# Prompt attention of a two-layer decoder step: tiles of 128 consecutive tokens in place of tiles by token class

**Profiler page.** The page is one execution under the profiler, slowest core; times in us unless marked ns, Lnnn a source line. Parts: engine busy times, 40 slices in busy tenths (PEclk is TensorE's granted clock), DMA queues, the critical chain, the costliest instruction groups (busy, mean ns, idle before and its releaser), DMA issues.

```text
span 1332.8 us, 26583 instructions
## 1 busy us (share of the span) xinstructions
PE 1225.5 (92%) x10736; PEld 1061.7 (80%) x10736; DVE 598.4 (45%) x1554; ACT 448.9 (34%) x860; POOL 216.8 (16%) x98
## 2 busy tenths in 40 slices
PE   7899997495999999999999899999899999988896
PEld 6788886494997998998888798888689888866656
DVE  5899999878205016135114332500613331174234
ACT  5544565433434233224223132322413322241022
POOL 0000000000331321220221122122122212213100
PEclk9899999698899999999999899999999999999897
DMA  9855669999998798788579479677937957987662
GB/s 391 321 213 198 254 249 308 330 365 349 354 371 297 252 346 310 249 308 310 201 260 360 149 263 359 236 269 277 355 126 256 371 189 269 344 288 295 259 238 87
DMA packets 65923, 373.98 MB, mean 281 GB/s; under 512 B 10240, under 2 KB 12672, under 8 KB 62976
## 3 DMA queue, kind: packets, MB, share of 16 engines
q1 hardware_dynamic: 65792, 372.18, 77.4%
HBM read 354.53 MB, written 192.21 MB: 410 GB/s over the span
## 4 chain that ended last, share of the span: by engine, by line
PE 71%; DVE 12%; issue 7%; DMA 5%; ACT 4%; SPq 1%; POOL 0%; DVEq 0%; ACTq 0%; POOLq 0%
PE pairA L476 10%; PE pairB L476 10%; PE pairA L477 8%; PE pairB L477 7%; DMA ring<-k_tiles 4%; PE pairC L673 4%; PE pairA L486 3%; PE pairA L487 3%; PE pairB L486 3%; PE pairC L518 2%; PE pairB L487 2%; PE pairA L838 2%; PE pairB L838 2%; ACT probs L1065 2%; PE pairC L627 1%
## 5 line engine op out<-in xcount | busy, mean ns | idle before, releaser
L1164 POOL TENSOR_TENSOR w_lo<-landing,w_hi 128x1024 fp32r<-128x1024 f32 x86 | 205.1, 2386 | 687.1 <-ACT w_hi L917 687.1
L917 ACT ACTIVATE w_hi<-landing 128x1024 fp32r<-128x1024 f32 x86 | 90.9, 1057 | 462.1 <-PE pairA L477 200.9
L1506 DVE COPY v_nat<-pairA 128x512 f32<-128x512 f32 x12 | 8.3, 692 | 239.3 <-PE pairA L715 239.3
L476 PE MATMUL pairA<-act_hi,w_hi 128*128 128x320 f32 x312 | 102.7, 329 | 13.2 <-issue 10.1
L476 PE MATMUL pairB<-act_hi,w_hi 128*128 128x320 f32 x312 | 100.5, 322 | 0.0
L476 PE MATMUL pairA<-act_lo,w_hi 128*128 128x320 f32 x312 | 98.9, 317 | 0.0
L476 PE MATMUL pairA<-act_hi,w_lo 128*128 128x320 f32 x312 | 98.7, 316 | 0.0
L476 PE MATMUL pairB<-act_hi,w_lo 128*128 128x320 f32 x312 | 97.3, 312 | 0.0
L476 PE MATMUL pairB<-act_lo,w_hi 128*128 128x320 f32 x312 | 97.3, 312 | 0.0
L477 PE MATMUL pairA<-act_hi,w_hi 128*128 128x256 f32 x312 | 89.1, 286 | 0.0
L477 PE MATMUL pairA<-act_lo,w_hi 128*128 128x256 f32 x312 | 89.0, 285 | 0.0
(11 more groups left out here) (395 smaller groups left out, 3058.3 us busy)
## 6 DMA issues: line engine op xcount, KB each, us to landing
kept<-cache SPq DMA_DIRECT2D x64, 2040.0 KB, 18.1
landing<-w_units SPq DMA_DIRECT2D x120, 512.0 KB, 7.1
ring<-k_tiles SPq DMA_DIRECT2D x104, 512.0 KB, 6.1
ring<-v_tiles SPq DMA_DIRECT2D x104, 512.0 KB, 5.6
kept<-cache SPq DMA_DIRECT2D x16, 2016.0 KB, 18.1
kept<-cache SPq DMA_DIRECT2D x8, 960.0 KB, 8.2
kv_new<-kT SPq DMA_DIRECT2D x24, 288.0 KB, 2.4
kv_new<-vT SPq DMA_DIRECT2D x24, 288.0 KB, 4.0
```

The source lines that it names most:

```text
L476: pe.matmul(tok(s, 0, SPLIT), lhs, x[:, k, 0:SPLIT], start=first, stop=last)
L917: act.activation(w_hi[:, m % 2, :], landing[:, m % LAND, :], ACT.Copy).then_inc(hi_done, 1)
L1164: return pool.tensor_tensor(dst, src, hi.bitcast(F32), ALU.subtract)
```

**Old kernel.**

| | before |
|---|---|
| median of 3 runs | 1338.73 us (1336.42 to 1342.66) |
| profiled execution, own time | 1334.55 us |
| its span in the trace | 1332.8 us |
| mean granted TensorE clock | 0.966 of full speed |
| PE busy | 1225.5 us, 92% |
| DVE / ACT / POOL busy | 598.4 / 448.9 / 216.8 us |
| bytes moved by DMA | 373.98 MB, mean 281 GB/s |

**Computes.**

```python
GROUPS = ((128, 1), (512, 4), (2048, 16))       # (window, stride d)
...
s = jnp.einsum('barhe,bjrhe->bhraj', qs, ks) * scale
s = jnp.where(mask, s, NEG_INF)
m = jnp.max(s, axis=-1, keepdims=True); p = jnp.exp(s - m); l = jnp.sum(p, axis=-1, keepdims=True)
o = jnp.einsum('bhraj,bjrhe->barhe', p / l, vs);  lse = m + jnp.log(l)
...
o = jnp.einsum('btgh,btghe->bthe', softmax(stack(lses)), stack(outs))   # one merge per head slot
y = jnp.einsum('bte,ed->btd', o * jax.nn.silu(z), w_out)
```

**Patch.** A prompt tile b is now 128 consecutive tokens (32 of each class, `IB = 32`), for b = 0 to 3, and both heads are computed side by side.

- **Scores** (L799, L805). Group 0 needs two blocks of 128 keys for a tile, b-1 and b (only its own for b = 0). Groups 1 and 2 are computed class by class: 32 queries of class c are the columns of the matmul and go to output partitions 32c to 32c+31, against the 128 keys of the class. That makes per tile 4 matmuls of 64 x 128 (2 for b = 0) and 16 of 32 output rows x 128. A tile is 512 wide (384 for b = 0), and four tiles are held (`HELD`) where two were.
- **Turn** (L733): 4 transposes per tile and head (3 for b = 0). The copies out (L1113 ACT, L1563 DVE) write a strided layout in which a class is contiguous over all b.
- **Mix**: `mix_near(b)` (L742) for group 0, 4 matmuls (2 for b = 0); `mix_classes` (L750) for groups 1 and 2, 16 matmuls once per chunk. One `gate_out` of 512 columns per chunk (L1569).
- **v_turn** of group 0 (L776): values must lie by consecutive tokens, so four transposes become 16 real matmuls of 32 output rows against the identity.
- **attention_end**: turn 2 and 3, `mix_near` 2 and 3 and `mix_classes` come after unit 0 of the next chunk; at the first chunk of a head group the key tiles of that step stand between the two `mix_near`, and at the tail the seven key tiles.
- **DVE's order**: `hand_over` and `q_fill` of groups 0 and 1 at the end of the chunk, `q_fill` of group 2 between the copy of tile 3's odd head and `gate_out`.
- **Masks**: 128 x 10 x 128, put together from the same input by 24 DMAs of 32 partitions where one DMA loaded 128 x 3072.
- `p_new` and `o_own` lie inside `s_probs`; qT and zT hold the prompt alone.

```diff
+IB = P // NCL
+BW = 4 * P
+KEY_AT = (P, 0, 0, 0)
+HELD = 4
...
-                pe.matmul(S[:, 0:512], qT[rows, 0, own], kT[rows, 0, NS:NT], start=True, stop=True)
-                pe.matmul(S[:, 512:640], qT[rows, 1, own], kT[rows, 1, own], start=True, stop=True)
-                pe.matmul(S[:, 640:768], qT[rows, 2, own], kT[rows, 2, own], start=True, stop=True)
+                for back in range(KEY_AT[b] // P, 2):
+                    for h in range(2):
+                        pe.matmul(S[h][:, back * P:(back + 1) * P], qT[rows[h], 0, b * P:(b + 1) * P],
+                                  block_of(kT[rows[h], 0, NS:NT], b - 1 + back), start=True, stop=True)
+                for g in range(1, NG):
+                    for c in range(NCL):
+                        at = NS + c * P
+                        for h in range(2):
+                            mm = pe.matmul(S[h][c * IB:(c + 1) * IB, (1 + g) * P:(2 + g) * P],
+                                           qT[rows[h], g, b * P + c * IB:b * P + (c + 1) * IB], kT[rows[h], g, at:at + P],
...
+                    for b in range(NCL):
+                        pe.matmul(V[c * IB:(c + 1) * IB, b * P:(b + 1) * P], v[:, c * P + b * IB:c * P + (b + 1) * IB],
+                                  ident[:, :], start=True, stop=True)
...
-            for c in range(6):
-                v = v_nat[:, 0, c, :] if c < 4 else v_nat[:, c - 3, r, :]
-                for h in range(2):
-                    mm = pe.matmul(DD[HD * h:HD * h + HD, 0:P], v[:, HD * h:HD * h + HD],
-                                   probsT[:, h, c * P:(c + 1) * P], start=c == 0, stop=c == 5)
+            for g in range(1, NG):
+                for c in range(NCL):
+                    for h in range(2):
+                        mm = pe.matmul(DD[HD * h:HD * h + HD, c * P:(c + 1) * P], v_nat[:, g, c, HD * h:HD * h + HD],
+                                       probsT[:, h, 1 + g, c, :, :].rearrange("p b i -> p (b i)"),
+                                       start=False, stop=g == NG - 1 and c == NCL - 1, skip_group_check=True)
...
+            turn_probs(chunk, 2)
+            turn_probs(chunk, 3)
+            mix_near(chunk, 2)
+            between()
+            mix_near(chunk, 3)
+            mix_classes(chunk)
...
+                pe.wait_ge(s_max, (hg * 2 + ch) * 8 - 2)
                 unit(N_IN1 + hg * U_HG + m, m % 2, act_hi, act_lo)
...
-            mix(hg * 2 + ch - 1, NCL - 1)
+            attention_end(hg * 2 + ch - 1, (lambda: key_tiles(hg - 1, 0, 0, STEPS[0])) if ch == 0 else
+                          lambda: None)
```

More of the change, by code:

```diff
@@ L615, in _ @@
                         mm.then_inc(proj_done, 1)
-            for i in range(1, 6):
+            for i in (1, 3, 4, 5):
                 pe.wait_ge(consts_in[i], 16)
@@ L741, in turn_probs @@
[L741 to L745, removed]
-                        pe.wait_ge(qkv_out, hg * U_HG + (ch + 1) * U_CH)
[L747 to L752, removed]
+                    elif b == 2:
+                        pe.wait_ge(s_max, chunk * 8 + 4)
+                    elif b == 3:
+                        pe.wait_ge(qkv_out, hg * U_HG + (ch + 1) * U_CH)
@@ L754, in group @@
+                    mm.then_inc(s_done, 1)
                 for ch in range(2):
@@ L760, in group @@
                             pe.wait_ge(v_ready, (hg * 2 + ch) * 6 + i // 2)
+                        if i == 0 and not (first and ch == 0):
+                            pe.wait_ge(s_max, (hg * 2 + ch) * 8 - 2)
                         if not (first and m < 2):
@@ L792, in group @@
                         rows_to_columns(hg - 1, 1)
-                    scores(ch, 2)
-                    if ch and not first:
                         pe.wait_ge(sot_out, hg * 4)
-                    turn_probs(ch, 0)
-                    turn_probs(ch, 1)
+                    turn_probs(hg * 2 + ch, 0)
                     if ch == 0 and first:
@@ L802, in group @@
                     v_turn(ch, 2, DD)
+                    scores(ch, 2)
                     scores(ch, 3)
[L804 to L812, removed]
+                    pe.wait_ge(v_ready, (hg * 2 + ch) * 6 + 6)
+                    mix_near(hg * 2 + ch, 0)
+                    turn_probs(hg * 2 + ch, 1)
+                    mix_near(hg * 2 + ch, 1)
             group(0, True)
@@ L1082, in group @@
                         if i == U_CH - 1:
-                            exp(0)
-                            exp(1)
-                            if ch == 0 and not first:
-                                exp_rows(hg - 1, 1)
+                            for u in range(4):
+                                exp(u)
                         act.wait_ge(proj_done, N_IN1 + hg * U_HG + m + 1)
@@ L1108, in group @@
                             split_hi(N_IN1, hg, U_HG, m + 2)
-                    for r in range(NCL):
-                        probs_out(2 * r)
-                        if r < NCL - 1:
-                            exp(2 * r + 2)
-                            exp(2 * r + 3)
+                    if ch == 0 and not first:
+                        exp_rows(hg - 1, 1)
+                    even_out(chunk, 0)
+                    exp(4)
+                    exp(5)
+                    even_out(chunk, 1)
+                    exp(6)
+                    exp(7)
             group(0, True)
@@ L1540, in group @@
                 for ch in range(2):
                     chunk = hg * 2 + ch
+                    if not (first and ch == 0):
+                        odd_out(chunk - 1, 2)
+                        odd_out(chunk - 1, 3)
+                        if ch == 0:
+                            q_fill(hg - 1, 0, 2)
+                        gate_out(chunk - 1)
                     if first:
```

267 lines of the change are left out of this document (147 added, 120 removed).

**After the run.** The edit saved 3.4% of the run time.

| | before | changed |
|---|---|---|
| median of 4 runs | 1339.18 us | 1293.76 us (1290.59 to 1296.44) |
| ratio, with its 95% interval | | 0.9659 (0.9627 to 0.9691) |
| profiled execution, own time | 1334.55 us | 1294.41 us |
| span / granted clock | 1332.8 us / 0.966 | 1292.6 us / 0.954 |
| PE / DVE / ACT busy | 1225.5 / 598.4 / 448.9 us | 1158.1 / 559.0 / 420.3 us |

The change makes the kernel 3.4% faster. The forecast was 1283, the range 1258 to 1308: the time lies inside, some 11 us worse than the number. In the profiled executions 40.1 us are gone where the sum said 55.5. PE's busy time fell by 67.4 us, so the work that was to go did go; a part came back as idle time of PE (107.3 us of the span before, 134.5 after).

What follows compares the result with a forecast made beforehand. The prediction took PE to bound the kernel, busy 92% of the span. Chunks save 61.5 us, the tail 2; DMA in head group 0 loses 7, the start 1: 55.5 off the 1338.7 us median gives 1283 us, range 1258 to 1308.

Steps and rivals of the forecast that it cites:

- Scores, turns, mix: PE's attention work in a chunk: smaller score tiles save 6.9 us, fewer transposes 2.1, fewer mix matmuls 1.95.
- Values of group 0: PE's value turn in each chunk: 16 matmuls replacing four transposes take 2.15 us, 1.7 lost (0.4 to 3.1).
- rival of strict order: PE matmuls: one for a busy part holds all later ones, values cost 3.5 us, total 1293 us; chance 0.2.
- DMA in head group 0: Key tiles behind head group 0 come at 515 us but are wanted at 508.5: about 7 us lost (0 to 12).
- Waits: PE in the attention stretch: 0.2 us more waiting per chunk, another 1.1 in second chunks of groups 1 to 3.
- One sign: PE's attention stretch after unit 9: about 12 us long if the forecast is right.
- Start: Kernel start: 24 mask DMAs delay the weight load some 6 us; 1 us lost, bounds 1 gained to 6 lost.
- The loop edge: PE's idle 5.3 us at the loop edge stays, costed at nothing; bounds 0 and 2 x 5 us gained.
- The tail: The last chunk, without unit 0 to hide behind: gate at 26.5 us after unit 9, saving 2 us, not 9.
- key tiles and mixes about 7: Part of the tail's estimate: key tiles and mixes before the gate take about 7 us.

Runs made afterwards that it cites:

- e7: The change, with the scores of a tile issued head after head instead of alternating heads: 1332.14 us, ratio 0.9959 to the kernel before.
- e1: The change, with the 50 row copies of the attention stage left out: 1277.95 us, ratio 0.9570 to the kernel before.
- e3: The change, with group 0's value matmuls reordered so that four neighbours go to four different output parts: 1281.05 us, ratio 0.9577 to the kernel before.
- e4: The change, with the five row copies at the end of a loop group's second chunk issued earlier in that chunk: 1324.92 us, ratio 0.9903.
- e5: The change, at the tail alone: last two mix pieces ahead of the seven key tiles, gate ahead of q_fill of group 2: 1286.98 us, ratio 0.9622.
- e9: The change, with PE's loop alone written out three times, so PE has no jump back: 1290.37 us, ratio 0.9632 to the kernel before.
- e2: The kernel before, with the same 50 row copies left out as in e1: 1333.73 us, ratio 0.9966.
- e10: The kernel before, with PE's loop written out so PE has no jump back: 1319.10 us, ratio 0.9845.
- e12: e11, with row copies of a head group's second chunk issued after the next group's first key tiles, the last group's at the tail: 1269.44 us, ratio 0.9511.
- e11: The change with the edits of e3, e5 and e9 together: 1275.84 us, ratio 0.9549 to the kernel before.

**Why the prediction was right in the whole and short by 15 us.**

Reckoned where unit 3 of each chunk starts (the fourth, since they count from 0), the profiled executions part as follows (us, measured against predicted): start +1.0 (+1); chunks of head group 0 -8.7 (-9.1) and -1.6 (-2.1); first chunks of groups 1 to 3 -8.8, -8.9, -8.8 (-9.1 each); second chunks of groups 1 and 2 -2.4 and -3.8 (-8.0 each); tail +1.8 (-2). The sum is -40.2.

- **Scores, turns, mix**: right. A tile took 1.24 us where 1.2 was taken; the turns of a chunk come to some 3.5 us and the mix to 4.0, by the timeline from 812 to 831 us, where 3.45 and 3.9 were taken. That heads side by side carry this term was said with one row, 823.37 of the earlier trace rows; e7 shows how much hangs on it, 38 us.
- **Values of group 0**: 2.39 us for 2.15; right in size, though as the middle of two prices it was a guess and not a mechanism. The rival of strict order, 3.5 us, did not come. The rule that the Trainium skill, "TensorE: Matmul & The Clock Gate", Part 3, states would have given about that price; the 2.39 us speak against it. The rival's time of 1293 agrees with the measured one only by chance, for the difference lies in other terms.
- **DMA in head group 0**: right in place and size: predicted 7 lost, measured 6.0 from unit 0 ahead of the wait to unit 1 behind it (that stretch grew by 10.0, and by 4.0 in other chunks, where the moved pieces alone lengthen it). The wait itself is 4.56 us, not 7.
- **Waits**: right, 0.18 and 0.88 us in a first chunk, and 0.6 and 0.9 more in second chunks, where 1.1 was taken. One sign was misjudged: it put the stretch behind unit 9 at 12 us, 9.1 off 21.1, and it is 7 to 8, because the last pieces of the attention, which the prediction itself placed behind unit 0, leave the stretch too.
- **Start**: +1 here, as predicted, but this is within the spread. In the other profiles with the same start (e1, e3, e4, e5, e7, e9) unit 3 of the first chunk stands between 0.4 us ahead of the kernel before and 1.8 behind it, and the kernel before by itself is 0.9 and 1.1 ahead in e2 and e10. So the 24 mask loads have no price that repeats.
- **The loop edge**: this step failed. "The idle loop edge, ended by no semaphore, I cost at nothing: it stays." Its bounds left room for a gain and none for a loss. It did not stay: 5.30 and 4.82 us became 9.25 and 9.64. That makes 8.8 of the 9.8 us by which the two second chunks fall short in these two executions; in e5's profile, with the same loop, the edges are 6.44 us each, 2.8 more than before together, and the two chunks fall short by 3.6. What the runs showed in its place: the jump waits for code, the code comes by DMA, and its packet starts 7.1 and 7.5 us into the jump where it started 3.5 and 2.9 us into it before. The shorter stretch brings the jump sooner behind transfers that the longer one had let through: weights and key tiles (e1 against e2), and perhaps the row copies. Asking what the shorter work would now collide with, as was done for head group 0, would have found it. DMA stood at 0.58 in that gap and at 0.73 over a loop chunk.
- **The tail**: the second miss, 3.8 us. The gate was put at 26.5 us behind unit 9, and stood at 31.1 (1126.5 to 1157.63). The term that failed is "key tiles and mixes about 7": they took 15.1 us (1142.51 to 1157.63). The last pieces of the mix wait there for seven key tiles, of which six come late, 6.1 us of waits in all. Without row copies (e1) the same stretch takes 11.0 us with 2.4 of waits, so the copies make a part of it; e5, with the mix ahead of the tiles, gives back 6.6 us.

In the medians the change is worth 45.4 us and in the two profiled executions 40.1; the shortfall against 55.5 is 10 by the one and 15 by the other. The time lies inside the range because the room left there for other terms was wide enough, not because the losses at the edge and the tail were foreseen. What the change is worth by itself depends on what stands at the edges: without copies 55.8 us (1333.73 to 1277.95; that this is near the forecast's 55.5 is chance, since the forecast has 7 us lost behind copies that are left out there), without jumps 28.7 (1319.10 to 1290.37). Why the kernel before gains as much as 19 us in the median without its jump, and 15.4 in the profile, is not fully settled: 14.7 are there when the last chunk begins, of which 10.1 are idle time; the units behind the gap, which no longer run at a low clock, give 1.9 and 2.3 more.

**What to carry to other kernels.**

When work on a bound engine shrinks, everything behind it comes earlier and meets what was issued at the start of that stretch: look for transfers, and for jumps that must load code, that the longer stretch had covered, and price them as waits. Small matmuls are worth what runs beside them: put neighbours in the program on different rows and columns of the array, and look at the order of the inner loops first (e3 and e7 change only that order). In this kernel bulk copies were best behind the transfers that somebody waits for, singly and not in a burst (e12 against e11, and e4).

**What was not expected of the hardware.**

- A jump back on PE took 3.4 us with DMA idle and up to 9.9 us with DMA full; before, 5.4 and 5.9. It ended 1.1 to 1.5 us after a 16 KB load of instructions had come in, every time.
- Two heads on different 64 rows of PE run side by side completely if their matmuls alternate (32 rows in 0.59 us), and not at all if 16 of one stand ahead of 16 of the other (0.57 us for each). Four rounds of eight would take 4 x 0.11 = 0.44, by the price of an L737 row (0.22 for two); some 0.15 are left for the change of shape. The Trainium skill, "TensorEngine Tiling (Array Packing)", Key Properties, says that such a change drains the engine; the remainder agrees with it, and nothing here measures it by itself.
- DVE's small copies slowed down beside POOL's subtraction. In e5 eight of 64 x 4 took 5.04 us where their like take 0.65, in the very time in which POOL subtracted:

```profile
1141.71 0.18 DVE L1499 COPY q_row<-q_old 64x32 f32<-64x32 f32 x1
1141.81 5.04 DVE L1502 COPY q_row<-q_old 64x4 f32<-64x4 f32 x8
```

```profile
1141.77 4.97 POOL L1224 TENSOR_TENSOR mid_lo<-res,mid_hi 128x512 fp32r<-128x512 f32 x4 [17.35 <-ACT mid_hi L1186]
```

Four of the eight copies take 1.25 us each there, as long as one instruction of POOL; e11 and e12 show the same (four of 1.24 to 1.27). That holds back key tiles there by 2.15 us, and may be part of why only 6.6 of e5's 11 us remain at the end.
